# Queries in single-pass parts, and the third group's scores by residue of 16, in an eight-core decoder trunk

## What was changed

- Queries of all pairs but the first are projected in the three single passes too, from the high and low parts of the tokens; their weight blocks are split into parts (eight blocks for a pair in place of five), in a ring of four places, in a new order on ScalarE and GpSimd.
- Tokens are laid out by residue of 16 in place of 4. The rows of the scores are four places of 32, one for each residue of 16 within the residue of 4, 20 of each filled (10 queries, two heads): 128 output rows in place of 80.
- The scores of group 2 are made once for a pair, for all residues, by 16 plain fp32 matmuls of 64 keys, each into its own 32 rows. The keys and queries of group 2 are no longer kept in parts. Probabilities are 520 columns wide in place of 712, and 64 of them are written twice by the normalising for the transpose.
- The transposes take 116 rows of probabilities, five for a residue in place of six, and put the rows back in order by a permutation matrix.

```diff
@@ -46,14 +46,21 @@
 HALF = 512
+SUB = 4
+DEEP = NL // SUB
 L0, L1 = (NQ + 128) // RES, (NQ + 512) // RES
-AT0, AT1, ATQ = NL - L0, NL - L1, NL - NQL
+M0, M1, NQD = L0 // SUB, L1 // SUB, NQL // SUB
+AT0, AT1, ATQ = DEEP - M0, DEEP - M1, DEEP - NQD
 NROW = 2 * NQL
+PLACE, FILLED = 32, 2 * NQD
+SROW = (SUB - 1) * PLACE + FILLED
 NK0 = RES * L0
 KX0, KX1, KX2 = 0, NK0, NK0 + L1
-NKEY = KX2 + NL
+NKEY = KX2 + DEEP
 S_AT = HALF - KX2
...
@@ -99,9 +103,10 @@
 NBLK = W_GATE[1] + KC
-SPLIT = [PER_HP * hp + b for hp in range(HPAIRS) for b in (K2, K1, K0, V0, V1)]
-PER_HP_SPLIT = len(SPLIT) // HPAIRS
-NRAW, NW = 8, 3
+FIRST_SPLIT, NEXT_SPLIT = (K2, K1, K0, V0, V1), (K2, Q2, K1, Q1, K0, Q0, V0, V1)
+SPLIT = [PER_HP * hp + b for hp in range(HPAIRS) for b in (NEXT_SPLIT if hp > 0 else FIRST_SPLIT)]
+NRAW, NW = 8, 4
 CHUNK_LIST = [("2a", 2, K2), ("2b", 2, K2), ("Q", 2, Q2), ("1a", 1, K1), ("1b", 1, K1), ("Q", 1, Q1), ("0", 0, K0), ("Q", 0, Q0),
...
@@ -217,13 +222,13 @@
-QUERIES = (ATQ, (RES, NL), (NQL, 1))
+QUERIES = (ATQ, (RES * SUB, DEEP), (NQD, 1))
 SETS = {
...
     "2b": (HALF, (HALF, 1)),
-    "1a": (AT1, (2, NL), (L1, 1)),
-    "1b": (2 * NL + AT1, (2, NL), (L1, 1)),
-    "0": (AT0, (RES, NL), (L0, 1)),
+    "1a": (AT1, (2 * SUB, DEEP), (M1, 1)),
+    "1b": (2 * NL + AT1, (2 * SUB, DEEP), (M1, 1)),
+    "0": (AT0, (RES * SUB, DEEP), (M0, 1)),
     "Q": QUERIES,
...
@@ -276,21 +283,23 @@
         mixed = [places[:, at_prob:at_prob + HPAIRS * 2 * NQ], rope[:, :]]
-        IN_PARTS = (0, 2)
+        IN_PARTS = (0,)
+        NQPAD = NG + len(IN_PARTS)
         keys, queries = {}, {}
         for g, n in enumerate((NK0, RES * L1, SEQ)):
-            for table, name, shape in ((keys, "keys", [P, n]), (queries, "queries", [P, RES, NROW])):
+            for table, name, shape in ((keys, "keys", [P, n]), (queries, "queries", [P, RES, SUB * PLACE])):
                 table[g] = [m.sb(f"{name}{g}_{part}", shape, F32R) for part in ("hi", "lo")] if g in IN_PARTS else m.sb(f"{name}{g}", shape)
...
         zsil = m.sb("silu_z", [P, HPAIRS, NQ])
-        top = [m.sb(f"top{s}", [NROW, 1]) for s in range(RES)]
-        bias = [m.sb(f"bias{s}", [NROW, 1]) for s in range(RES)]
-        den = [m.sb(f"den{s}", [NROW, 1]) for s in range(RES)]
+        top = [m.sb(f"top{s}", [P, 1]) for s in range(RES)]
+        bias = [m.sb(f"bias{s}", [P, 1]) for s in range(RES)]
+        den = [m.sb(f"den{s}", [P, 1]) for s in range(RES)]
         rstd = m.sb("rstd", [P, SEQ])
         warm = m.sb("warm", [P, 1])
+        order = m.sb("rows_in_order", [P, SROW])
         v_all = m.sb("v_turned_in", [P, NK0 + 2 * NOWN])
...
@@ -509,26 +518,38 @@
                     pe.wait_ge(s_rotq, NG * (hp + 1))
                     wait(pe, s_mask, n)
-                    for g, at, k in ((0, KX0, slice(0, NK0)), (1, KX1, slice(s * L1, (s + 1) * L1)), (2, KX2, slice(s * NL, (s + 1) * NL))):
-                        c = S_AT + at
-                        out = bank_s[0:NROW, c:c + k.stop - k.start]
-                        if g in IN_PARTS:
-                            last = three_passes(pe, out, [part[:, s, :] for part in queries[g]], [part[:, k] for part in keys[g]])
-                        else:
-                            last = pe.matmul(out, queries[g][:, s, :], keys[g][:, k], start=True, stop=True)
+                    pe.wait_ge(s_qpad, NQPAD)
+                    hi_lo = [part[:, s, :] for part in queries[0]]
+                    three_passes(pe, bank_s[:, S_AT:S_AT + NK0], hi_lo, [part[:] for part in keys[0]])
+                    last = pe.matmul(bank_s[:, S_AT + KX1:S_AT + KX2], queries[1][:, s, :], keys[1][:, s * L1:(s + 1) * L1], start=True, stop=True)
                     last.then_inc(s_sc, 1)
+                def third_scores(hp):
+                    pe.wait_ge(s_rot, NKC * (hp + 1))
+                    pe.wait_ge(s_rotq, NG * (hp + 1))
+                    pe.wait_ge(s_qpad, NQPAD)
+                    wait(pe, s_mask3, hp)
+                    for s in range(RES):
+                        for j in range(SUB):
+                            rows = slice(j * PLACE, (j + 1) * PLACE)
+                            at = s * NL + j * DEEP
+                            last = pe.matmul(bank_s[rows, HALF + s * DEEP:HALF + (s + 1) * DEEP], queries[2][:, s, rows], keys[2][:, at:at + DEEP],
+                                             start=True, stop=True)
+                    last.then_inc(s_sc3, 1)
                 def transpose(hp, s):
                     at, reader = turn_half(hp, ("p", s))
                     pe.wait_ge(s_norm, 4 * hp + s + 1)
+                    if hp == s == 0:
+                        pe.wait_ge(s_order, 3)
                     pe.wait_ge(*reader)
-                    square = keep.ident[0:NROW, 0:NROW]
+                    square = order[0:SROW, :]
                     for i in range(NTILE):
                         size = min(P, KX2 - i * P)
-                        pe.transpose(bank_t[0:size, at + i * NROW:at + (i + 1) * NROW], prob[s][:, i * P:i * P + size], square)
-                    for t in range(NPAIR):
-                        i = NTILE + t
-                        last = pe.transpose(bank_t[:, at + i * NROW:at + (i + 1) * NROW], prob[s][:, KX2 + t * P:KX2 + (t + 1) * P], square)
+                        pe.transpose(bank_t[0:size, at + i * NROW:at + i * NROW + SROW], prob[s][0:SROW, i * P:i * P + size], square)
+                    last = pe.transpose(bank_t[:, at + NTILE * NROW:at + NTILE * NROW + SROW], prob_twice[s][0:SROW, :], square)
                     last.then_inc(s_tr, 1)
...
@@ -703,6 +724,7 @@
                         times_v(hp - 1, 1)
                     project(hp, CV + 1)
+                    third_scores(hp)
                     scores(hp, 0)
...
@@ -834,42 +856,47 @@
                 act.activation(like(rv_group0, CV), chosen(rstd[:], CV), ACT.Copy).then_inc(s_rv0, 1)
-                act.activation(rv_own[:, :, NX0:], cols(rstd[:], AT1, (RES, NL), (L1, 1)), ACT.Copy)
+                act.activation(rv_own[:, :, NX0:].rearrange("p s (j n) -> p s j n", j=SUB), cols(rstd[:], AT1, (RES, NL), (SUB, DEEP), (M1, 1)), ACT.Copy)
                 act.wait_ge(s_rv0, 1)
...
                     now, before = hp < HPAIRS, hp > 0
-                    n = PER_HP_SPLIT * hp
+                    n = SPLIT.index(PER_HP * hp) if now else len(SPLIT)
                     if now and before:
-                        w.act_hi(act, n + 2)
+                        w.act_hi(act, n + 3)
                     if before:
...
                         exps(hp - 1, 3)
+                    if now and before:
+                        w.act_hi(act, n + 4)
+                        w.act_hi(act, n + 5)
                     if hp == 1:
...
                         prob_copy(hp - 1, 0)
-                    if now and before:
-                        w.act_hi(act, n + 3)
-                    if before:
                         if not now:
...
                     if now:
-                        w.act_hi(act, n + 4)
+                        for i in (n + 6, n + 7) if before else (4,):
+                            w.act_hi(act, i)
+                    first_of_next = n + len(NEXT_SPLIT if before else FIRST_SPLIT)
                     if before:
...
                         prob_copy(hp - 1, 2)
+                        w.act_hi(act, first_of_next)
                         prob_copy(hp - 1, 3)
                     if now:
-                        w.act_hi(act, n + 5)
+                        if not before:
+                            w.act_hi(act, first_of_next)
+                        w.act_hi(act, first_of_next + 1)
                         v_copy(hp, 0)
+                        w.act_hi(act, first_of_next + 2)
                         v_copy(hp, 1)
-                        w.act_hi(act, n + 6)
                         exps(hp, 0)
...
@@ -884,9 +911,11 @@
                     pool.wait_ge(s_turn, NKQ * hp + c + 1)
-                    wait(pool, s_sc, 4 * hp if j > 0 else max(0, 4 * hp - 2))
                     g, to = CHUNKS[c][1], slice(KPLACE[c], KPLACE[c] + SIZES[c])
+                    if g == 2:
+                        wait(pool, s_sc3, hp)
+                    else:
+                        wait(pool, s_sc, 4 * hp)
                     cos_part, sin_part = straight[slot][:, 0:SIZES[c]], turned[slot][:, 0:SIZES[c]]
...
@@ -899,35 +928,39 @@
                 pool.memset(keep.ones[:], 1.0).then_inc(s_const, 1)
+                for table in (*map(f, (part[:] for part in queries[0])), queries[1][:], queries[2][:]):
+                    pool.memset(by_place(table)[:, :, FILLED:], 0.0).then_inc(s_qpad, 1)
                 pool.memset(keep.ident[:], 0.0).then_inc(s_ident, 1)
...
                 pool.wait_ge(s_ident, 2)
+                for e in range(2):
+                    pool.tensor_copy(order[:, e * NQL:(e + 1) * NQL].rearrange("p (j n) -> p j n", j=SUB),
```

(117 more changed lines are left out.)

13 lines of the change are left out of this document (5 added, 8 removed).

## The program it belongs to

```python
WIN_DIL = ((128, 1), (512, 4), (2048, 16))     # window, dilation; 16 heads of 64, 1024 tokens
...
proj = h @ w_in                                 # h = rmsnorm(x); q, k, v of each group, and z
q, k = rope(proj_q), rope(proj_k)
for g, (window, dilation) in enumerate(WIN_DIL):
    # query t sees t - j*dilation, j = 0 .. window // dilation
    o_g, lse_g = dilated_window_attention(q[:, :, g], k[:, :, g], v[:, :, g], dilation, window // dilation)
o = sum(softmax(lse over g) * o_g)              # one softmax over the keys of all three groups
y = (o * silu(z)) @ w_out
x = x + rmsnorm(y)
x = x + (p[i] @ ple_w_proj[i]) * sigmoid(x @ ple_w_gate[i])
```

## Baseline

| what | value |
| --- | --- |
| time, median of 3 | 635.57 us (635.56 to 635.67) |
| profiled execution | 639.94 us, span 638.2 us on the slowest core |
| TensorE matmul busy | 613.1 us, 96% of the span |
| VectorE busy | 391.1 us, 61% |
| ScalarE busy | 272.3 us, 43% |
| GpSimd busy | 243.1 us, 38% |
| granted TensorE clock, cores | 0.960 to 0.964 |

### One profiled run, no edit

One profiled execution on the slowest core, in us unless ns is written; L12 is line 12 of the kernel. 1 busy time (PEld: TensorE's weight loads), 2 busy tenths in 40 slices (PEclk: granted clock), 3 DMA queues, 4 the chain that ended last, 5 costly groups with the idle time before them and its releaser, 6 DMA issues. The chain is left out here.

```text
span 638.2 us, 12220 instructions; the slowest of 8 cores (635.8 to 638.2 us)
## 1 busy us (share of the span) xinstructions
PE 613.1 (96%) x4652; PEld 576.2 (90%) x4652; DVE 391.1 (61%) x928; ACT 272.3 (43%) x683; POOL 243.1 (38%) x245
## 2 busy tenths in 40 slices
PE   2999999999999999999999999999999899999988
PEld 2589999999999999999999999998889898999988
DVE  4766397388388388488488488454551526994332
ACT  4843206306306306406406406247540534885431
POOL 3458245365365365266256256000000102992010
PEclk9999799999999999999999999999999998888878
DMA  8936012312312312312312302264679583767541
GB/s 250 321 103 179 21 59 79 128 51 86 130 46 91 130 42 92 132 36 102 128 36 97 133 27 107 102 194 127 209 211 289 211 259 115 221 195 220 180 133 33
DMA packets 24777, 84.63 MB, mean 133 GB/s; under 512 B 3056, under 2 KB 4752, under 8 KB 24592
## 3 DMA queue, kind: packets, MB, share of 16 engines
q1 hardware_dynamic: 24384, 83.73, 40.9%
q10 hardware_dynamic: 336, 0.13, 0.1%
HBM read 83.33 MB, written 0.52 MB: 131 GB/s over the span
## 5 line engine op out<-in xcount | busy, mean ns | idle before, releaser
L145 PE MATMUL all_bank_p<-layer_h_hi,all_w_hi 128*128 128x336 f32 (+2 forms) x480 | 167.1, 348 | 11.5 <-DVE layer_h_lo L1044 11.5
L147 PE MATMUL all_bank_p<-layer_h_hi,all_w_lo 128*128 128x336 f32 (+2 forms) x480 | 160.8, 335 | 0.0
L146 PE MATMUL all_bank_p<-layer_h_lo,all_w_hi 128*128 128x336 f32 (+2 forms) x480 | 160.8, 335 | 0.0
L193 POOL TENSOR_TENSOR all_w_lo<-all_w_raw,all_w_hi 128x1024 fp32r<-128x1024 f32 x39 | 93.0, 2386 | 116.5 <-ACT all_w_hi L187 116.5
L145 PEld LDWEIGHTS all_bank_p<-layer_h_hi,all_w_hi 128*128 128x128 f32 x480 | 91.4, 190 | 19.8 <-issue 13.9
L147 PEld LDWEIGHTS all_bank_p<-layer_h_hi,all_w_lo 128*128 128x128 f32 x480 | 91.3, 190 | 6.1
L146 PEld LDWEIGHTS all_bank_p<-layer_h_lo,all_w_hi 128*128 128x128 f32 x480 | 91.6, 191 | 5.2
L767 ACT ACTIVATE at_x_or_values_and_prob<-at_x_or_values_and_prob,at_bias 80x712 f32<-80x712 f32 x32 | 28.5, 892 | 144.1 <-DVE at_bias L1002 144.1
L951 DVE TENSOR_TENSOR at_rope_parts_or_mixed<-all_bank_p,all_sin 64x160 f32<-64x160 f32 (+3 forms) x120 | 69.5, 579 | 1.6
L948 DVE TENSOR_TENSOR at_rope_parts_or_mixed<-all_bank_p,all_cos 128x512 f32<-128x512 f32 (+2 forms) x37 | 27.4, 739 | 45.3 <-PE all_bank_p L147 40.1
L493 PE MATMUL all_bank_p<-all_h_queries,all_w_raw 128*128 128x160 f32 x368 | 54.5, 301 | 0.0
(11 more groups left out here) (248 smaller groups left out, 1181.5 us busy)
## 6 DMA issues: line engine op xcount, KB each, us to landing
all_w_raw<-w SPq DMA_DIRECT2D x136, 512.0 KB, 4.9
all_w_raw<-xt SPq DMA_DIRECT2D x8, 512.0 KB, 3.5
at_x_or_values_and_prob<-xk SPq DMA_DIRECT2D x5, 512.0 KB, 10.4
ta_pp_weights<-pw SPq DMA_DIRECT2D x1, 1024.0 KB, 8.7
all_h_queries<-xq SPq DMA_DIRECT2D x1, 640.0 KB, 12.2
all_cos<-xk SPq DMA_DIRECT2D x1, 512.0 KB, 13.3
all_sin<-xk SPq DMA_DIRECT2D x1, 512.0 KB, 14.3
at_deep_prob<-xk SPq DMA_DIRECT2D x1, 512.0 KB, 15.4
```

Source lines behind the costliest of these rows:

```text
L145: pe.matmul(out, lhs[0], rhs[0], start=first, stop=False)
L146: pe.matmul(out, lhs[0], rhs[1], start=False, stop=False)
L147: return pe.matmul(out, lhs[1], rhs[0], start=False, stop=last)
L193: eng.tensor_tensor(self.lo[n % NW][:], self.raw[SPLIT[n] % NRAW][:], f(self.hi[n % NW][:]), ALU.subtract).then_inc(self.s_lo, 1)
```

## A guess before measuring

TensorE was taken to bound the head-pair loop: query projections -10.5 us, third scores -6 us and transposes +2.8 us sum to -14 us, giving 621.5 us, range 612 to 635.

## On the chip

The edit cost 2.9% of the run time.

The changed kernel takes 652.75 us (median) where the kernel before took 635.62 us beside it: a ratio of 1.0291, 95% interval 1.0194 to 1.0387. It is slower, by about 2 to 4%.

The account below looks back on a forecast made before the run.

Parts of the forecast that it names:

- TensorE sets the end in the loop over pairs: Head-pair loop: TensorE is busy for all 60.00 us of a middle stretch, so only its own stream is priced.
- a query chunk costs 1.8 us in 24 single passes: Query projections: 24 passes at 0.075 us in place of 2.3 us plain; -0.5 us, 21 times, so -10.5 us.
- The third group's scores: Scores in each pair: 32 records of 64 columns, 1.05 us in place of 1.9 us; 8 times, -6 us.
- The transposes: Transposes of probabilities: five of 116 take 0.51 us where six of 80 take 0.42 us; 32 times, +2.8 us.
- the low parts of the weight blocks, made on GpSimd, could come late: First values' projection: GpSimd's low parts may come late and give some of the gain back; no size given.
- The strongest way to the other side: Query projections: 160-column passes at 0.144 us make 24 take 3.5 us, 21 chunks add 25 us, about 657 us; slower 0.20.

## Review

### Why the prediction was wrong

It forecast 621.5 us, faster; the change made the kernel 17 us slower (652.75 against 635.62 us; 645.27 against 628.53 us on another chip). The main cause is that TensorE's single passes do not cost in proportion to their columns, in two ways that add up to about 22 us: the passes of the queries, priced at 0.075 us, have a floor of 0.112 us, and the passes of keys and values, which the forecast left out, became longer because the new layout cuts their tokens into runs that are no whole groups of four elements.

- **That TensorE sets the end in the loop over pairs** was right. It was busy for all 60.00 us of the stretch from 240 to 300 us before and after, and on core 5 the distances between its starts account for the loss (+19.0 us in the seven largest groups, where the pairs ended 17.3 us later).
- **That a query chunk costs 1.8 us in 24 single passes, in place of 2.3 us plain,** was the step of the sum that failed. The price, 0.075 us for a pass of 160 columns, was scaled down from 0.12 us for 256 columns, the shortest pass in the profile. The passes follow at 0.112 us, and they did so with the tokens in 1, 4, 8, 16 or 40 runs as long as the runs were whole groups of four, or 16 runs of 10. So 24 passes cost 2.7 us, and with the turns from and to plain fp32 2.83 us. With the queries alone put back to plain fp32, the pairs ended 10.3 us earlier. The forecast was -10.5 us; the sign was wrong. The floor could be read in the profile before, though not in a single pass: plain matmuls of one column with the same 128 columns of weights follow there at 0.112 us (shown below).
- **What the sum left out altogether** was the projection of keys and values. The change speaks of queries and scores, but the layout by residue of 16 also changes how these passes read their tokens: 16 runs of 18 elements in place of 4 of 72, and 8 of 42 in place of 2 of 168. A pass of 288 columns went from 0.130 to 0.150 us and one of 336 from 0.153 to 0.163 us, 24 passes for two and four chunks in each of eight pairs. Put alone into the kernel before, these runs made the pairs end 13.1 us later; taken alone out of the changed kernel, 11.9 us earlier.
- **The third group's scores,** forecast at -6 us, came out at -6.6 us together with the second group's, but by luck, for two errors cancel. The 16 small matmuls of a pair took 0.58 us, less than the 1.05 us forecast, so the third group's scores alone went from 15.0 to 4.7 us on core 5. The turn from plain fp32 that the third group used to pay now falls partly behind the second group's scores, which went from 5.4 to 9.1 us.
- **The transposes,** forecast at +2.8 us, cost +1.2 us. One of 116 columns is followed by the next after 0.099 us where one of 80 took 0.069, in proportion as forecast; but the work behind the last of the five starts after 0.037 us on average, so five cost 0.44 us where six cost 0.40.
- **That the low parts of the weight blocks, made on GpSimd, could come late** did not happen to any cost that can be seen: putting back the plain queries, and with them five split blocks for a pair in place of eight, made the pairs end 10.3 us earlier, no more than the passes account for.
- **The strongest way to the other side,** a pass under 256 columns that is not as cheap as its columns, named the right place and gave 657 us. It priced the pass at 0.144 us; it measured 0.112, and the unpriced runs of keys and values made up the difference, so that 657 lies near 652.75 us by luck.

With both causes undone (plain queries, and the tokens of keys and values in one run), the kernel took 0.9928 of the kernel before (0.9902 to 0.9954), so what is left of the change is a gain of about 4 us. Of what is left, only the scores of the third group shorten TensorE's stream (by 6.6 us on core 5, with the second group's).

That the two losses and this gain make up the change is shown by the sum: the pairs ended at 406.0 us with both undone and at 429.7 us changed, 23.7 us, where the two single undoings give 22.2 us. The rest is a fall of the clock to 1.2 GHz near 70 to 82 us, which cost a core 0, 1.7 or 3.4 us before the pairs ended, and not the same in every run. With that time taken off on each core (an estimate from the granted clock of its trace), the median ends are 407.6 us in the kernel before and 428.7 us in the changed one, 417.8 with plain queries, 414.9 with the tokens in one run and 404.3 with both. The single undoings then give 10.9 and 13.8 us, together 24.7, and both at once 24.4. Less the 3.3 us by which the kernel with both undone ends before the kernel before, that is the whole 21.1 us of the change.

### What to carry to other kernels

```profile
68.22 0.36 PE L601 MATMUL all_bank_o<-all_ident,at_deep_prob 128*128 128x1 f32 x2
68.44 0.27 PE L601 MATMUL all_bank_o<-all_ident,at_deep_prob 128*72 128x1 f32 x2
68.64 0.28 PE L604 MATMUL all_bank_o<-all_ident,at_rstd 128*64 128x1 f32 x2
```

In the changed kernel the weight loads of a query chunk start every 0.112 us as well. That loading the weights holds the query passes is the likely reading; no run changed the columns of their weights. The Trainium skill (TensorE: Matmul & The Clock Gate, "LDWEIGHTS (loading the stationary operand)") gives the load of weights as their columns divided by 1.2 in ns; by that an estimate is 107 ns for 128 columns and 60 ns for 72, near the 112 and 65 measured. But the transposes in the kernel before also load 128 columns of weights, from 80 partitions, and follow at 0.07 us, so that rule does not hold for all loads here.
- Above the floor, a pass's time goes by the aligned groups of four fp32 elements that its moving operand touches, about 0.0018 us for each: 288 columns took 0.129 us in 72 whole groups, 0.140 in 76, 0.147 to 0.151 in 80 and 0.260 in 144. The Trainium skill (Advanced Engine Details and Errata, "SBUF Cachelines") names lines of 16 bytes, full performance for accesses that hit the same line and a penalty where each access has a different one; the measurement agrees with the size of the line and adds that jumping between whole lines is free (72 runs of four, 0.129 us).
- Plain matmuls of 64 columns into four separate groups of 32 output rows overlap well: 32 records in 0.58 us, 0.018 us each, where two groups of rows with 80 columns had 0.041 us.
- One and the same kernel, that before, ran its convolution layer at a granted clock near 0.81, between the levels of 1.2 and 2.4 GHz, in one profile, and had a mean clock of 0.992 and 7 us less time on another chip. Within its loop over the pairs it fell to 1.2 GHz once, at 71.2 us on core 5, after TensorE had run matmuls of a single moving column from 67.85 us on.
